# The router stage of a two-layer trunk: output products ahead of the first count, a gather in whole 128x128 tiles, and an expert stage that begins on half its channels

**Trace summary.** The page is one execution under the profiler, slowest core; times in us unless marked ns, Lnnn a source line. Parts: engine busy times, 40 slices in busy tenths (PEclk is TensorE's granted clock), DMA queues, the critical chain, the costliest instruction groups (busy, mean ns, idle before and its releaser), DMA issues.

```text
span 1328.5 us, 25842 instructions
## 1 busy us (share of the span) xinstructions
PE 1312.3 (99%) x11096; PEld 649.2 (49%) x11096; DVE 639.2 (48%) x1455; ACT 284.3 (21%) x424; POOL 87.2 (7%) x115
## 2 busy tenths in 40 slices
PE   8999999999999999999999999999999999999998
PEld 4778888888896433333333333333333333333343
DVE  4878666666776233532532424333253253342436
ACT  3883444444583100010010001001001001000102
POOL 2401111111001100000000000000000000000100
PEclk9999999999999999999999999999999999999999
DMA  7815555556467999999999999999999999999991
GB/s 262 316 52 184 193 190 189 189 189 206 158 262 279 326 322 399 418 412 410 420 416 406 417 420 403 417 419 408 413 420 410 407 419 418 406 413 419 420 405 74
DMA packets 124084, 441.94 MB, mean 333 GB/s; under 512 B 7278, under 2 KB 17584, under 8 KB 109392
## 3 DMA queue, kind: packets, MB, share of 16 engines
q1 hardware_dynamic: 119360, 424.57, 81.6%
q0 software_dynamic: 4624, 15.87, 3.3%
HBM read 430.84 MB, written 9.57 MB: 332 GB/s over the span
## 4 chain that ended last, share of the span: by engine, by line
PE 96%; DVE 2%; ACT 1%; issue 1%; DMA 0%; SPq 0%; DVEq 0%; ACTq 0%
PE psum L1496 66%; PE psum L423 8%; PE psum L425 8%; PE psum L424 8%; PE psum L1146 2%; PE psum L1466 1%; DVE w_lo L403 1%; ACT res L874 0%; DMA res<-in_x 0%; PE psum L1339 0%; DVE res L1847 0%; ACT gain_mla L788 0%; PE psum L439 0%; ACT early L788 0%; PE psum L1246 0%
## 5 line engine op out<-in xcount | busy, mean ns | idle before, releaser
L1496 PE MATMUL psum<-raw_more,hT 128*32 128x512 f32 x1656 | 535.7, 592 | 0.0
L1496 PE MATMUL psum<-raw,hT 128*32 128x512 f32 x1032 | 334.9, 592 | 0.0
L1496 PE MATMUL psum<-raw_more,xg 128*32 128x512 f32 x1704 | 248.1, 592 | 0.8 <-issue 0.8
L1496 PE MATMUL psum<-raw_more,xg_odd 128*32 128x512 f32 x1680 | 244.9, 592 | 0.0
L2210 DVE STREAM_TRANSPOSE hT<-hid 32x128 f32<-32x128 f32 x672 | 203.0, 302 | 10.3
L2200 DVE SCALAR_TENSOR_TENSOR hid<-hid,psum 96x512 f32<-96x512 f32 x56 | 38.3, 684 | 315.2 <-PE psum L1496 314.5
L1087 ACT ACTIVATE hid<-psum 96x1024 f32<-96x1024 f32 (+1 forms) x32 | 29.2, 913 | 673.5 <-PE psum L1496 485.0
L1496 PEld LDWEIGHTS psum<-raw_more,xg 128*32 128x32 f32 x1704 | 72.8, 110 | 163.5 <-issue 163.5
L1496 PEld LDWEIGHTS psum<-raw_more,xg_odd 128*32 128x32 f32 x1680 | 71.9, 110 | 156.8 <-issue 156.8
L1496 PE MATMUL psum<-raw,xg_odd 128*32 128x512 f32 x1008 | 147.3, 592 | 0.0
L1496 PE MATMUL psum<-raw,xg 128*32 128x512 f32 x984 | 143.8, 592 | 0.0
(11 more groups left out here) (317 smaller groups left out, 1338.9 us busy)
## 6 DMA issues: line engine op xcount, KB each, us to landing
raw_more<-in_moe_w_gate SPq DMA_DIRECT2D x71, 1024.0 KB, 15.6
raw_more<-in_moe_w_up SPq DMA_DIRECT2D x70, 1024.0 KB, 14.5
raw_more<-in_moe_w_down SPq DMA_DIRECT2D x69, 1024.0 KB, 15.6
raw<-in_moe_w_down SPq DMA_DIRECT2D x43, 1024.0 KB, 15.5
raw<-in_moe_w_up SPq DMA_DIRECT2D x42, 1024.0 KB, 15.1
raw<-in_moe_w_gate SPq DMA_DIRECT2D x41, 1024.0 KB, 15.3
raw<-in_ffn_w_gate SPq DMA_DIRECT2D x14, 1024.0 KB, 5.1
raw<-in_ffn_w_up SPq DMA_DIRECT2D x14, 1024.0 KB, 5.3
```

The source lines that it names most:

```text
L1496: return pe.matmul(psum[rows_q, bank, cols], stationary, moving, start=start, stop=stop, tile_position=(0, rows_q.start), skip_group_check ...
```

**Starting point.**

| | us |
|---|---|
| median of 3 executions | 1331.26 |
| span of the profiled execution | 1328.5 |
| TensorE busy in the span | 1312.3 (99%) |
| VectorE busy | 639.2 (48%) |
| ScalarE busy | 284.3 (21%) |
| granted TensorE clock over the span | 1.000 |
| last output product of the RG-LRU block ends | 433.1 |
| first product of the first expert begins | 443.91 |

**Computes.**

```python
y = hs.astype(h.dtype) * gate_br
h = h + y @ w_out                      # end of the RG-LRU block
xt = rmsnorm(h, norm_ffn[1])           # T = 256 tokens, D = 1024
logits = (xt @ w_router)               # 8 experts
top_val, top_idx = lax.top_k(logits, 2)
gates = softmax(top_val)
# each expert: swiglu of its own tokens
out_e = (silu(x_e @ w_gate[e]) * (x_e @ w_up[e])) @ w_down[e]
# weighted sum of a token's two experts, residual add, final rmsnorm
```

**Patch.** TensorE's program: `count(0)`, and the transposes of the second tile's residual, come after the last output product and not between its parts. `gather_rows` makes one 128x128 product for 128 channels where it made four of 32 columns; this holds for the gather at the end of a pass too. `logits(1)` comes after the first four channel groups of the first tile's gather. The idle-bank products go from 28, 12 and 16 to 10, 12 and 4, the last ones after the pass count is loaded. In VectorE's program the last residual half and one gain product come ahead of the first key and one-hot. ScalarE squares the last half before it copies the transposed tokens. `xg_copy` signals after each half, and the first expert waits for the second half only at channel group 4.

```diff
+        xg_half = sem("xg_half")
@@ ScalarE
             xT_copy(0)
-            act.wait_ge(res_ready, LRU_HALVES + TT + 1)
-            square(1, 0, xn_moe)
+            for b in range(2):
+                act.wait_ge(res_ready, LRU_HALVES + TT + b + 1)
+                square(1, b, xn_moe)
             xT_copy(1)
-            act.wait_ge(res_ready, LRU_HALVES + TT + 2)
-            square(1, 1, xn_moe)
@@ TensorE
-                        if n == 1 and (t, b) == (1, 1):
-                            count(0)
-                            transpose_residual(1, 0)
@@ gather_rows
-                for rows_q in QUARTERS:
-                    c0 = a * P + rows_q.start
-                    mm = tile(rows_q, BANK_T[a // 4], cols, xn_moe[:, t, c0:c0 + 32], onehot[:, t],
-                              start=t == 0 and a % 4 == 0, stop=t == TT - 1)
-                return mm
+                return pe.matmul(psum[:, BANK_T[a // 4], cols], xn_moe[:, t, a * P:(a + 1) * P], onehot[:, t],
+                                 start=t == 0 and a % 4 == 0, stop=t == TT - 1, skip_group_check=True)
@@
+            count(0)
+            transpose_residual(1, 0)
+            transpose_residual(1, 1)
             pe.wait_ge(onehot_ready, 1)
             pe.wait_ge(xn_ready, TT + LRU_HALVES + 1)
             for a in range(4):
                 gather_rows(a, 0)
-            transpose_residual(1, 1)
+            logits(1)
             for a in range(4, KT):
                 gather_rows(a, 0)
-            logits(1)
-            keep_busy(28, BANK_IDLE)
+            keep_busy(10, BANK_IDLE)
             count(1)
             keep_busy(12, BANK_IDLE)
@@
-            keep_busy(16, BANK_IDLE)
             pe.wait_ge(plan_ready, 1)
             n_pass = pe.value_load(n_pass_i[0:1, 0:1], min_val=1, max_val=3)
+            keep_busy(4, BANK_IDLE)
@@ expert, TensorE
-                pe.wait_ge(xg_v, n + 1)
+                if e > 0:
+                    pe.wait_ge(xg_v, n + 1)
+                else:
+                    pe.wait_ge(xg_half, p + 1)
@@
+                            if (e, m, w, a) == (0, 0, 0, 4):
+                                pe.wait_ge(xg_v, n + 1)
@@ VectorE
             select(0)
+            with_gain(0)
+            residual(1, [1])
             first_key(0)
             first_one_hot(0)
-            with_gain(0)
-            residual(1, [1])
             xT_copy(1)
@@ xg_copy
-                    ins = dve.tensor_copy(xg[:, 4 * h:4 * h + 4, :], ...)
-                ins.then_inc(xg_v, 1)
+                    dve.tensor_copy(xg[:, 4 * h:4 * h + 4, :], ...).then_inc((xg_half, xg_v)[h], 1)
```

More of the change, by code:

```diff
@@ L2178, in xg_copy @@
                     dve.wait_ge(xg_ps, 2 * p + h + 1)
-                    ins = dve.tensor_copy(xg[:, 4 * h:4 * h + 4, :], psum[:, BANK_T[h], 0:4 * SLOT_TOKENS].rearrange(
-                        "p (a b) -> p a b", b=SLOT_TOKENS))
-                ins.then_inc(xg_v, 1)
+                    dve.tensor_copy(xg[:, 4 * h:4 * h + 4, :], psum[:, BANK_T[h], 0:4 * SLOT_TOKENS].rearrange(
+                        "p (a b) -> p a b", b=SLOT_TOKENS)).then_inc((xg_half, xg_v)[h], 1)
             def transpose_tokens_of(p, e, to_xg):
```

**Effect.** The edit hardly moved the run time (-0.35%).

| | before | after |
|---|---|---|
| median | 1330.45 us (6 runs, 1329.26 to 1332.06) | 1325.76 us (6 runs, 1325.23 to 1326.67) |
| span of the profiled execution | 1328.5 us | 1323.2 us |
| granted TensorE clock | 1.000 | 1.000 |

The ratio is 0.9965, with a 95% interval of 0.9954 to 0.9976: the kernel is 4.7 us faster, and the interval runs from 3.2 to 6.1 us. The forecast took 3.1 us off 1331.26, the median of the first three runs; three more runs put the kernel before at 1330.45.

What follows compares the result with a forecast made beforehand. TensorE was taken to set the end, through the experts' start. The sum 1.4 - 0.3 + 1.0 + 0.8 = 2.9 us, plus some 0.2 us of overlap, gave 3.1 us off, or 1328.2 us, range 1327.0 to 1330.2.

Steps and rivals of the forecast that it cites:

- an earlier start of the experts moves the end by as much: Expert stage: TensorE runs 877.48 us without a gap, so an earlier start moves the end equally while the weight ring keeps up.
- the order brings 1.4 us: Second tile, ahead of the experts: logits end about 1.4 us earlier; ranking, count and second one-hot move by the same.
- the later part brings 1.7 us: Second gather to first expert: terms of 1.0, 0.8 and 0.2 us gained, less 0.3 us lost.
- 1.0 for the hole: Second gather: with a quarter of the instructions, the 1.02 us hole was expected to go, gaining 1.0 us.
- 0.3 for slower products of the wide gather: Gather: a channel group takes 0.26 us against 0.22, so 0.3 us is lost over eight groups.
- 0.8 for idle products: Around the pass count: sixteen idle products (1.0 us) ahead of it become four behind it, gaining 0.8 us.
- 0.2 for an overlap: Load of the pass count: some 0.2 us more gained where the register load overlaps the gather.
- the 0.82 us at the loop entry stays: Loop's entry ahead of the experts: the hole of 0.82 us there stays in the main.
- the half-channel start only keeps the copy out of the way: First expert's start: the half-channel start only keeps the copy out of the way, with no term in the sum.
- the clock might fall: Experts' start: sparser idle products let TensorE's clock fall to half, for about 1334 us; chance of slower 0.05.

**Why the prediction missed: the order's term too small, the last link before the experts wrong, start-up not counted.**

**Main cause of the gain.** The experts' first product comes 3.93 us earlier, counted from the first product of `w_out`, the output product of the RG-LRU block (39.49 us before, 35.56 after: the router stage), and the 877.48 us behind it did not change. The new order and the lighter later part (wide gather, fewer idle products, half-channel start) share it about evenly. With the later part alone the stage took 37.52 us, 1.97 less, and the rest of the gain, 1.96 us, came when the order was added. The order alone, with the old gather and all idle products left in, brought only 1.37 us: its second one-hot matrix came 1.71 us earlier, and a hole in the second gather, a stop in which TensorE waited for nothing that the profile shows, was 1.38 us there and not 1.02. So the parts do not simply add up.

**That an earlier start of the experts moves the end by as much: right.** All eight traces have the same 877.48 us of expert products, so the weight ring kept up with a start 3.9 us earlier.

**That the order brings 1.4 us: the term of the sum that was most too small.** The second one-hot came 1.96 us earlier, 0.56 more than the forecast had. I had the transposes and copies to 0.1 us, but put the end of the second logits at 1.4 us earlier; they ended 1.9 us earlier (433.01 - 403.09 = 29.92 us after the first product of `w_out`, against 436.22 - 404.42 = 31.80). The four gather groups put ahead of the logits covered the wait for the copies (the copies ended at 432.16 us, the groups at 432.36), and the logits then ran in one piece of 0.72 us, where they had taken 1.05 us with a wait for VectorE's copy inside. I also said nothing of the idle products, which multiply zeros and only keep TensorE busy, ahead of the second count: with the old idle products back in the changed kernel, 28 there in place of 10, the second one-hot came 0.79 us later. That the order alone gave 1.37 us, close to my 1.4, is chance: it was 1.71 less 0.34 for a longer stretch behind it.

**That the later part brings 1.7 us: 0.3 too little, and by a path that was not the real one.** The terms were 1.0 for the hole, less 0.3 for slower products of the wide gather, 0.8 for idle products and 0.2 for an overlap. The stretch from the second one-hot to the first expert product went from 5.04 to 3.07 us, 1.97 less. Its parts do not add up as I had them:

- *The wide gather, 0.7 us.* Put back to 32 columns in the changed kernel, the stage took 37.01 us, 1.45 more. The wide product's price was right (16 instructions in 1.98 to 2.02 us, 0.25 us a channel group, against 0.20 to 0.23 in 32-column form), and the hole did go. But it is not a fixed 1.02 us: it was 0.83, 1.02, 1.25 and 1.38 us in four traces. And with the hole TensorE's load of the pass count costs 0.86 us behind the gather, where in the changed kernel it leaves no gap.
- *Four idle products in place of sixteen, behind the pass count, 0.8 us, while the 0.82 us at the loop entry stays.* With the old idle products in both places the stretch took 3.86 us, 0.79 more. But the 0.82 us did not stay. In the changed kernel the four idle products behind TensorE's load of the pass count start at 437.77, as the gather ends, so the load leaves no gap. With the 32-column gather the load leaves 0.86 us, and only 0.02 us lie between the four products and the expert; how much of the loop entry those products cover is not shown. What ends the stretch after the change is VectorE: its own load of the pass count takes 1.12 us, its loop entry follows, and the first half of the copy starts at 437.86, although TensorE had gathered since 435.91 and needs about 1 us for the first half. TensorE then waited 0.5 us for it. The forecast had VectorE nowhere in this stretch.

**That the half-channel start only keeps the copy out of the way: wrong.** With TensorE made to wait for the whole copy the stage took 36.04 us, 0.48 more. It pays because the copy had become the last link.

**That the clock might fall: it did not.** The granted clock was 1.000 in every trace, and 0.999 or 1.000 in every run. In the kernel with all but the order, TensorE sat idle for 1.06 us ahead of the second count, and the clock stayed at its upper level, 2.4 GHz.

**Where the 2.4 us between 1328.2 and 1325.76 lie.** 0.8 us is the base: I subtracted from 1331.26, and six runs gave 1330.45. 0.8 us is the router stage, 3.93 in place of 3.1. The last 0.8 us is the measured gain of 4.7 against 3.93 in the trace. The wrong steps alone would not have left the range of 1327.0 to 1330.2: 3.93 us off 1331.26 is 1327.3. The rest is not traced to the change: the first product of `w_out` starts anywhere from 403.09 to 404.88 us in eight traces, in stages that the change does not touch, and the unchanged kernel timed against itself came out 0.5 us lower. All five kernels with parts of the change also gained 0.4 to 0.7 us more than their router stage explains, so whether a few tenths belong to the changed programs stays open. The interval of 3.2 to 6.1 us holds the 3.93.

**What to carry to other kernels.**

Idle products meant to keep the clock are work in TensorE's order: put no more of them ahead of a wait than the wait lasts, and count them again when other work moves in beside them (28 in place of 10 ahead of the second count made the second one-hot 0.79 us late in the changed kernel). When several engines enter a loop by a value that each reads for itself, follow the value on every one of them: with TensorE's part shorter, VectorE's own read of 1.12 us became the last link. And take the gain of a stage from a point that start-up does not move; here start-up differed by 1.8 us between traces, nearly half of the 3.9 us gained.

**What the runs showed of the hardware.**

**A hole that follows the instruction count.** With the gather in 32-column products, of which TensorE gets through 119 instructions in 2.68 us, the engine stopped for 0.83 to 1.38 us in straight-line code, waiting for nothing that the profile shows. It stopped behind 26 instructions of the second gather in the kernel before, in its repetition and in the kernel with the new order alone, and behind 44 where 18 idle products (one instruction each) fewer stood ahead. The gather at the end of a pass stopped behind 119 of 128 instructions for 0.90, 1.01 and 1.28 us in the first three, and not at all in the last, where 30 fewer stood ahead. In the changed kernel the same count falls 72 instructions into the first expert (64 + 28 + 12 + 26 = 130 of gather and idling before the hole, against 16 + 10 + 12 + 16 + 4 = 58 ahead of the expert), where they come 108 ns apart (877.48 us for 8095), and no stop shows.

The fixed count is shown; the cause is not. The fetching of instructions, which would fall behind when they are short, would fit it. The kernel before has one packet of the instruction queue in this stretch, here in a view of the 0.3 us from 438.3 us on (queue: packets, MB, share of 16 engines):

```profile
q8 instruction: 1, 0.02, 18.8%
```

Work resumed at 441.07, 2.8 us after the start of that piece; in the kernel with the new order alone the packet moved from 437.4 and work resumed at 440.18, in the one with the 32-column gather from 436.5 and 438.94, so 2.8 and 2.4 us. But the queue serves all engines, and the packet does not follow TensorE's count: in the kernel before it moved with about 36 of TensorE's instructions to go to the place of the hole, in the changed kernel (at 436.5) with about 86. That the packet is TensorE's own is not shown.

The Trainium skill ("Runtime: NRT & Kernel Launch", section "Instruction fetch mechanics") says that instructions are fetched in blocks of 16 KiB while the current ones run, and that the cost is mostly hidden. The trace agrees on the size (83 packets, 1.36 MB, so 16.4 KB each). If the stop is such a fetch, it was not hidden here, by 0.83 to 1.38 us; no run here shows that it is one.

**Few wide products against many narrow ones.** A channel group of 128x96 takes 0.24 to 0.25 us as two 128-column instructions (32 in 3.81 us, 16 in 1.98) and 0.18 to 0.23 us as eight of 32 columns (128 in 2.85 us, 64 in 1.82 without the hole). The narrow form is the faster one by itself, and was the slower one here, because it spends four times the instructions and so met the hole.

The Trainium skill ("TensorE: Matmul & The Clock Gate", section "Wait — 56ns, not 53.3ns?") states that products never start less than about 25 ns apart however small they are. The traces differ where one instruction after the other goes to another 32-column part of the array (128*32 in the rows): 128 of the gather in 2.85 us are 22 ns each, and 64 of the logits, 8 columns wide, in 0.72 us are 11 ns each. The measurement decides.

**Reading one number into a register** on VectorE took 1.11 to 1.13 us in three traces, and it was 1.9 us from the write of the pass count (435.94) to the first work inside the loop (437.86). TensorE's own load left a gap of 0.86 us behind the 32-column gather and none behind the 128-column one, which no hole had held up; why it did is not shown.
